# Output weights of a retention loaded during its last head, the next ConvFFN's norms set between the groups of that projection, and the output stored in pieces

**Trace summary.** The page is one execution under the profiler, slowest core; times in us unless marked ns, Lnnn a source line. Parts: engine busy times, 40 slices in busy tenths (PEclk is TensorE's granted clock), DMA queues, the critical chain, the costliest instruction groups (busy, mean ns, idle before and its releaser), DMA issues.

```text
span 2352.1 us, 36094 instructions; the slowest of 8 cores (2338.7 to 2352.1 us)
## 1 busy us (share of the span) xinstructions
PE 2076.6 (88%) x11533; PEld 987.9 (42%) x11533; DVE 1163.5 (49%) x1897; ACT 1116.4 (47%) x1717; POOL 812.5 (35%) x823
## 2 busy tenths in 40 slices
PE   4789999984969999999999988798988899999991
PEld 1334444441433444444444444455554344444440
DVE  2454545440336771598144354635363775179603
ACT  3546656561335543344332365466775454344420
POOL 3334343330332330354131145353582433045303
PEclk7899999996989999999999998899999999999996
DMA  9113121005114434244433323122121445324433
GB/s 279 43 28 46 19 37 19 2 1 108 54 54 76 77 71 87 40 81 88 84 54 46 50 37 46 28 42 33 26 36 28 72 74 95 66 46 79 73 65 143
DMA packets 62932, 142.83 MB, mean 61 GB/s; under 512 B 3872, under 2 KB 18464, under 8 KB 62752
## 3 DMA queue, kind: packets, MB, share of 16 engines
q0 software_dynamic: 44592, 106.05, 27.1%
q1 hardware_dynamic: 18160, 34.47, 4.5%
HBM read 238.16 MB, written 8.39 MB: 105 GB/s over the span
## 4 chain that ended last, share of the span: by engine, by line
PE 73%; DVE 9%; issue 6%; ACT 4%; DMA 3%; POOL 3%; SPq 1%; DVEq 0%; POOLq 0%; ACTq 0%
PE psum L983 20%; PE psum L992 13%; PE psum L699 5%; PE psum L1707 5%; PE psum L418 4%; PE psum L392 4%; PE psum L405 4%; PE psum L1734 3%; PE psum L1487 3%; PE psum L1695 3%; PE psum L1476 2%; DMA wout<-a_w_out 1%; PE psum L934 1%; DVE acc L1166 1%; DVE hbf L1129 1%
## 5 line engine op out<-in xcount | busy, mean ns | idle before, releaser
L983 PE MATMUL psum<-xnh,wu 128*128 128x512 bf16 x2816 | 615.9, 381 | 13.2 <-DMA wu<-w_up 7.1
L983 PEld LDWEIGHTS psum<-xnh,wu 128*128 128x128 bf16 x2816 | 275.8, 98 | 352.3 <-issue 26.8
L1787 ACT ACTIVATE pT<-psum 128x1024 bf16<-128x1024 f32 (+1 forms) x320 | 270.9, 897 | 143.8 <-PE psum L1695 140.5
L992 PE MATMUL psum<-mT,wd 128*128 128x512 bf16 x1408 | 319.1, 384 | 0.7 <-DMA wd<-w_down 0.7
L916 POOL TENSOR_TENSOR mT<-sgf,acc 128x1024 bf16<-128x1024 bf16 x88 | 192.9, 2192 | 350.8 <-DVE acc L1169 350.7
L1166 DVE SCALAR_TENSOR_TENSOR acc<-psum,small,acc 128x1023 f32<-128x1023 f32 x176 | 225.7, 1282 | 83.1 <-ACT acc L1073 73.6
L1073 ACT ACTIVATE acc<-psum,small 128x1022 f32<-128x1022 f32 (+1 forms) x176 | 209.3, 1201 | 81.5 <-PE psum L983 57.3
L1169 DVE SCALAR_TENSOR_TENSOR acc<-psum,small,acc 128x1022 f32<-128x1022 f32 x176 | 225.4, 1281 | 18.4
L992 PEld LDWEIGHTS psum<-mT,wd 128*128 128x128 bf16 x1408 | 139.0, 99 | 171.3 <-issue 9.9
L1707 PE MATMUL psum<-vaug,pT 128*128 128x129 bf16 x2176 | 193.2, 229 | 19.8 <-DVE of L1813 12.2
L1707 PEld LDWEIGHTS psum<-vaug,pT 128*128 128x128 bf16 x2176 | 137.8, 101 | 87.6 <-issue 72.6
(11 more groups left out here) (193 smaller groups left out, 2688.5 us busy)
## 6 DMA issues: line engine op xcount, KB each, us to landing
wu<-w_up POOLq DMA_DIRECT2D x88, 512.0 KB, 5.2
wd<-w_down POOLq DMA_DIRECT2D x32, 704.0 KB, 6.4
x<-xT SPq DMA_DIRECT2D x4, 2048.0 KB, 19.3
xs<-xT SPq DMA_DIRECT2D x4, 2048.0 KB, 9.0
ring<-b_w_q_blocks POOLq DMA_DIRECT2D x32, 256.0 KB, 3.8
outT<-x SPq DMA_DIRECT2D x4, 2048.0 KB, 15.3
ring<-b_w_out_blocks POOLq DMA_DIRECT2D x27, 256.0 KB, 3.8
wvg<-a_w_in POOLq DMA_DIRECT2D x6, 1024.0 KB, 11.9
```

The costliest lines, as they stand in the source:

```text
L983: m = pe.matmul(PS(bb + rr), lhsT=self.wu[ws][:, kc, j * 128:(j + 1) * 128], rhs=self.xnv(rr)[:, kc, :], start=(kc == 0), stop=(kc == 7))
L992: m = pe.matmul(PS(self.dbank(i)), lhsT=self.wd[dc % 2][:, k, :], rhs=self.mT[:, k, rr * 512:(rr + 1) * 512], start=(k == 0), stop=(k == 21))
L1787: act.activation(out=pT[s % 3][:, :, w:512], in_=psum[:, s % 2 * 1024:s % 2 * 1024 + 1024].rearrange("p (a b) -> p a b", a=2)[:, :, w:512] ...
```

**Old kernel.**

- median of 3 runs: 2352.78 us (2352.76 to 2604.24; the last is a disturbed run)
- profiled execution, its own time: 2353.8 us
- its span on the slowest core, from the first to the last instruction: 2352.1 us (core 6; the others 2338.7 to 2351.9)
- PE busy: 2076.6 us, 88% of the span
- DVE, ACT, POOL busy: 1163.5, 1116.4, 812.5 us
- granted TensorE clock, mean over the span: 0.945 of full speed

**Task.**

```python
h = retention(rms_norm(x, a_norm_pre), w_in, w_out);  x = x + rms_norm(h, a_norm_post)
h = conv_ffn(rms_norm(x, ffn_norm_pre[0]), ...);      x = x + rms_norm(h, ffn_norm_post[0])
kv = rms_norm(x, kv_norm) @ w_kv
h = diff_attention(rms_norm(x, b_norm_pre), kv, ...); x = x + rms_norm(h, b_norm_post)
h = conv_ffn(rms_norm(x, ffn_norm_pre[1]), ...);      x = x + rms_norm(h, ffn_norm_post[1])
# retention: 4 heads, 16 chunks of 128 tokens; out = (silu(g) * rms_norm(o)) @ w_out   (2048 x 1024)
# conv_ffn: up-projection to 2 x 2816, causal depthwise conv of width 3, silu(g) * u, down-projection
```

**Patch.** It has four parts, of which the second and the third belong to the boundary between W and F0.

1. `w_out` comes laid out in blocks of 128 output features. POOL loads it by three DMAs in its retention loop: blocks 0 to 3 after chunk 47, blocks 6 and 7 after chunk 52, blocks 4 and 5 after chunk 60, each over memory that the retention has done with by then. `A_end` is gone; W's engines wait for single events. The last four transposes stand behind W's first group (`last_turn`). `hbw` and `xs2` move to memory that is free earlier.
2. The norms of F0's ranges 0 and 1 go into W's ranges 2 and 3: ACT squares two chunks behind its work on each of the groups 0 to 3, PE adds them up behind each of these groups, and the root follows at group 5. DVE makes `xnh` of range 0 behind W's range 2.
3. W's range 3 is normed inside F0: its last statistic behind the first 8 matmuls of the up-projection, its multiplications on DVE between the taps of blocks 0 and 1, as F1 does it already. `F0.load_first` moves ahead of W's additions on POOL.
4. In F1's second half the last four groups of the down-projection go by range, (6,0), (7,0), (6,1), (7,1), and range 2's root is taken behind group 14. The output is stored in 8 pieces, ranges 1 and 0 whole, ranges 2 and 3 in three pieces each, each as soon as its chunks are added.

```diff
+    def load_wout(pool, i):
+        d0, d1 = ((0, 4), (6, 8), (4, 6))[i]
+        pool.dma_start(out=wout[:, d0:d1].rearrange("p a b c -> p a (b c)"), in_=a_w_out_r[d0:d1].rearrange("a p n -> p a n")).then_inc(*e_wo[i].inc("in"))
...
+            if i == 47:
+                pool.wait_ge(a_g.sem, a_g[47])
+                load_wout(pool, 0)
+            if i == 52:
+                pool.wait_ge(a_g.sem, a_g[51])
+                load_wout(pool, 1)
+            if i == 60:
+                pool.wait_ge(a_qk.sem, a_qk[15, 3])
+                load_wout(pool, 2)
...
+    def last_turn(pe):
         pe.wait_ge(a_ktok.sem, a_ktok[63])
         pe.wait_ge(a_yT.sem, a_yT[62])
-        ytr(63).then_inc(*a_tr.inc("last"))
+        pe.wait_ge(a_y.sem, a_y[63])
+        for ec in range(4):
+            m = pe.transpose(PS(7).bitcast(BF16)[:, ec * 128:(ec + 1) * 128], ybf[:, ec * 128:(ec + 1) * 128], ident_bf)
+        m.then_inc(*a_tr.inc("last"))
...
                 m.then_inc(*self.mm.inc((r, dc)))
+                if i == 0:
+                    last_turn(pe)
+                if i == 1:
+                    pe.wait_ge(a_yT.sem, a_yT[63])
                 if dc > 0:
                     self.pe_stat(pe, r, dc - 1)
-            self.pe_stat(pe, r, 7)
+                if r >= 2 and dc < 4:
+                    for c in (2 * dc, 2 * dc + 1):
+                        if (r, c) == (3, 0):
+                            pe.wait_ge(F0.ln.sem, F0.ln[0])
+                        F0.pe_stat(pe, (r - 2, c), 5, c == 0, c == 7)
+            if r < 3:
+                self.pe_stat(pe, r, 7)
...
                 act.activation(out=self.sq[i % 2], in_=PS(self.bank(r, dc)), func=AF.Square).then_inc(*self.s.inc((r, dc)))
+                if r >= 2 and dc < 4:
+                    if dc == 0:
+                        self.put_away(act, r - 2)
+                    for c in (2 * dc, 2 * dc + 1):
+                        F0.act_sq(act, (r - 2, c), xr[r - 2][:, c, :])
+                if r >= 2 and dc == 5:
+                    F0.act_rstd(act, r - 2)
...
+            return {30: 6, 31: 2}.get(r * 8 + dc, (r * 8 + dc) % 5)
...
+        def put_away(self, eng, r):
+            eng.wait_ge(self.xd.sem, self.xd[r, 5])
+            eng.wait_ge(self.xp.sem, self.xp[r, 7])
...
+        def dve_chunk(self, dve, r, c):
+            if c == 0:
+                dve.wait_ge(self.rs.sem, self.rs[r])
+                dve.wait_ge(e_xs2.sem, e_xs2[r])
+            dve.wait_ge(self.h.sem, self.h[r, c])
+            dve.tensor_tensor(out=self.hb[:, c, :], in0=self.hb[:, c, :], in1=self.rstd, op=ALU.mult).then_inc(*self.n.inc((r, c)))
+            if c % 3 == 2:
+                dve.wait_ge(self.n.sem, self.n[r, c])
+                dve.tensor_tensor(out=xr[r][:, c, :], in0=self.hb[:, c, :], in1=xs2[:, c, :], op=ALU.add).then_inc(*self.xd.inc((r, c)))
...
     def W_pool(pool):
-        A_end(pool)
-        for i in range(2):
-            pool.dma_start(out=wout[:, i * 8:(i + 1) * 8, :], in_=a_w_out[i * 1024:(i + 1) * 1024, :].rearrange("(c p) n -> p c n", p=128)).then_inc(*e_wo[i].inc("in"))
+        pool.wait_ge(a_g.sem, a_g[63])
+        F0.load_first(pool)
         for r in RNG:
-            pool.wait_ge(e_xs2.sem, e_xs2[r])
-            W.pool(pool, r, xs2)
+            W.pool(pool, r)
...
     def W_sp(sp):
-        A_end(sp)
+        sp.wait_ge(a_rot.sem, a_rot[15, 3, 1])
...
     def W_act(act):
-        A_end(act)
+        act.wait_ge(a_o.sem, a_o.total)
+        act.wait_ge(a_sTb.sem, a_sTb.total)
         act.preload_act_table_set("natural_log_exp_and_others")
...
     def W_dve(dve):
-        A_end(dve)
-        for r in RNG:
-            dve.wait_ge(e_xs2.sem, e_xs2[r])
-            W.dve(dve, r, xs2)
+        for r in range(3):
+            for c in range(8):
+                W.dve_chunk(dve, r, c)
+            if r == 2:
+                F0.dve_xn(dve, 0)
+        F0.dve_xn(dve, 1)
...
+            self.order = [self.groups, self.groups if prev is None else self.groups[:12] + [(6, 0), (7, 0), (6, 1), (7, 1)]]
...
-                            if self.first and (hf, fc, j, rr) == (0, 0, 0, 0):
-                                c3_pe_stat(pe, 7)
+                            if (hf, fc, j, rr) == (0, 0, 0, 0):
+                                if self.first:
+                                    c3_pe_stat(pe, 7)
+                                else:
+                                    W.pe_stat(pe, 3, 7)
...
+                    if self.first and (hf, i) == (1, 14):
+                        self.act_post(act, 1, 0)
...
-                    if self.first:
-                        for c in {(0, 0): range(4), (0, 1): (4, 5), (1, 0): (6, 7)}.get((fc, j), ()):
+                    for c in {(0, 0): range(4), (0, 1): (4, 5), (1, 0): (6, 7)}.get((fc, j), ()):
+                        if self.first:
                             C_dve_chunk(dve, c)
+                        else:
+                            W.dve_chunk(dve, 3, c)
...
+    PIECES = [(r, c0, c1) for r, cuts in ((1, (0, 8)), (0, (0, 8)), (2, (0, 3, 6, 8)), (3, (0, 3, 6, 8))) for c0, c1 in zip(cuts[:-1], cuts[1:])]
...
     def out_sp(sp):
-        F1.end(sp)
-        for r in RNG:
-            sp.dma_start(out=outT_v[:, :, r * 512:(r + 1) * 512], in_=xr[r]).then_inc(*e_out.inc(r))
-        sp.wait_ge(e_out.sem, e_out.total)
+        for n, (r, c0, c1) in enumerate(PIECES):
+            if c1 < 8 or c0 == 0:
+                sp.wait_ge(F1.xd.sem, F1.xd[r, 5 if c1 == 8 else c1 - 1])
+            sp.wait_ge(F1.xp.sem, F1.xp[r, 7 if c1 == 8 else c1 - 2])
+            sp.dma_start(out=outT_v[:, c0:c1, r * 512:(r + 1) * 512], in_=xr[r][:, c0:c1, :]).then_inc(*e_out[n].inc("out"))
+        for e in e_out:
+            sp.wait_ge(e.sem, e["out"])
...
```

**Outcome.** Faster: a run takes 2.4% less time than it did.

The changed kernel takes 2297.16 us (median; 2294.36 for the profiled execution), before 2352.77; the ratio is 0.9761, its 95% interval 0.9743 to 0.9778. Profiled once more, with runs of its own, it took 2296.27 (0.9749 to 0.978). In most series, of both kernels, some executions are disturbed and some per cent longer; medians hold them (this one too, 2296.03 without it), ratios leave them out. The forecast was 2298.

What follows compares the result with a forecast made beforehand. PE's matmuls were taken to set the end nearly everywhere, with `wout` in the chain; -38.9 - 32.9 + 23.2 + 6.4 + 9.9 - 22.6 = -54.9 took 2353.8 to 2298.9, 2298 for the median, range 2285 to 2314.

Steps and rivals of the forecast that it cites:

- (f): F1's second half and tail: earlier norm, a wait for `wd`, less left to store at the end; -22.6 in sum.
- The credit of 19.8: Behind the last addition: 4.2 of stores left instead of 24.0, as 512 KB remain instead of 8 MB.
- (a): W's head: W's first group follows the retention's last output at once, without waiting for `wout`; -38.9.
- (b): F0's head: the gap from W's end to the up-projection's full pace goes; -32.9.
- (c): W's ranges 2 and 3: PE waits eight times for F0's norm squares, queued on ACT behind scaling; +23.2.
- Rival 2: In W the squares run ahead on ACT and PE doesn't pause: 2272, chance 0.06.
- (d): W's ranges 2 and 3: the clock falls behind four of the eight new pauses, 1.6 each; +6.4.
- rival 1: All eight pauses in W, perhaps also the tail's, bring the clock down: 2304 to 2314, chance 0.22.
- (e): F0: a new wait for block 3 of `wu`, issued behind POOL's additions, 7.1 + 2.8; +9.9, bounds 5 and 12.
- Rivals 3 and 4: No F0 wait for `wu`, 2288, chance 0.05; clock stays down from range 2's first pause until F0, 2361, chance 0.02.
- Gives 32.9 and takes 39.5: Boundary of W and F0: the change's second part gains 32.9 at F0's head and costs 39.5 elsewhere.

Runs made afterwards that it cites:

- the second profiles: The changed kernel and the kernel before, each profiled once more without an edit; the changed one took 2296.27, the one before had 521.3 + 938.4 in the untouched stretches.
- paced_stores: Changed kernel with ranges 1 and 0 stored in 512 KB pieces, each released by a product of POOL: 2290.89 (0.9727 to 0.9752).
- whole_stores: Changed kernel with ranges 2 and 3 stored whole, 2 MB each, instead of in three pieces: 2297.11 (0.9733 to 0.9778).
- late_stats: Changed kernel with PE taking a group's two column sums behind the next group, ACT's order kept: 2270.91 (0.9638 to 0.9669).
- undo_norms: Changed kernel with F0's norms of ranges 0 and 1 back behind W and W's range 3 finished before F0: 2293.88 (0.9735 to 0.9766).
- tail_dve: Changed kernel with the last two additions of range 3 moved from POOL to DVE: 2293.79 (0.9728 to 0.9756).

**Why the prediction came out as it did.**

The median, 2297.16, is 0.8 from the forecast, the profiled execution, 2294.36, 4.5 below the sum's 2298.9. That it came so near is luck in part, as errors of both signs stand in it (in brackets by the second profiles): stretches that the change doesn't touch were 5.1 shorter (1.8), W and F0 together 4.7 shorter than worked out (3.1), and the tail with F1 4.6 longer (5.3), mostly by one step that was wrong.

**The step that failed** is (f)'s "Ranges 1 and 0 go out in F1's second half beside weight loads issued three blocks ahead: 0." Three blocks ahead didn't cover it: of the four blocks of `wu` issued between 2030 and 2070 the slowest took 10.0 to land, where the kernel's median is 5.4; PE stood 4.11 for it (2.4 to 4.4 on the eight cores), and the clock fell behind the pause, to 0.71 from 2055 to 2063. paced_stores takes 4.0 away. The prediction had named this as what would make it wrong.

**Within (f), the last piece was mis-sized**: 5.8 instead of 4.2, and not by the DMA. The piece landed in 2.8, under my 3.4. The 3.2 that I estimated from the Trainium skill (DMA: Bandwidth & Descriptors, section "Anatomy of one DMA") is 0.4 too long here; that section describes GpSimd's DMAs, and SP issues this one. It would also have lowered my sum by 0.2, not by 1.0, as it stands for the 3.4 alone. POOL's closing instruction ended the span; before, it lay under the 24.0 of stores, so no row showed it as a bound. The credit of 19.8 was nearly all from issuing ranges early, not from pieces, as whole_stores shows. The earlier norm (-4.96, as worked out) and the wait for `wd` (1.8 for 2.1) came as forecast.

**(a) and (b)**: -39.3 for -38.9 and -32.7 for -32.9. The slow head of W, which (a) counted as equal, cost 1.0 instead of 2.4 (4.65 for 3.62 here, 9.47 for 7.07 in the earlier trace rows); that lies in W's stretch. **(c)**: eight waits, 2.69 and 2.70 in the two groups 0, 1.77 in the six others, 16.0 in all as forecast. Rival 2 fell: the squares do stand behind the scaling, and late_stats shows that PE's place for the sums alone made the pause.

**(d)**: 4.5 on core 3 for 6.4. Three of its eight groups behind pauses were slow (5.30, 5.30 and 4.68 instead of 3.61); on cores 0 to 7 there were 3, 1, 2, 3, 2, 3, 3 and 1, 18 of 64. The Trainium skill (TensorE: Matmul & The Clock Gate, section "A second HAM failure mode: psum-queue depth-cycling") is right that such pauses let the clock fall, which the 1.26 ones of the earlier trace rows didn't show; but not all eight of a core did, 1 to 3 where I had taken four, so rival 1 fell.

**(e)**: 7.5 to 8.4 for 9.9, inside its bounds; the wait was 6.5 instead of 7.1, and the slow matmuls behind it are the rest. Rivals 3 and 4 fell with it and with (d).

**"Gives 32.9 and takes 39.5"** held in sign: undo_norms is 2.4 faster in the medians, which the overlapping intervals don't decide, and 3.8 in the two stretches (-27.6 and +23.8), for the 6.6 of the prediction. The 9.9 in it are the third part's, and undo_norms takes both parts back.

**What to carry to other kernels.**

Work that is moved under another stage's matmuls must also move in the order of the engine that waits for it: here one group's distance between a square on ACT and its sum on PE was worth 25 us, as much as the move itself brought (23.8). A 2 MB store that started 2 us ahead of a weight load took that load's slack here, though on another queue; released in pieces of 512 KB by events of the loop it didn't. And after a long tail is cut, look for what it covered: first the engine that finishes last, here POOL, whose closing instruction ended 5.57 behind its last addition.

**What the hardware showed that I had not expected.**

- POOL's closing instruction ends 5.56 or 5.57 behind POOL's last addition in the four kernels where I read it, before and whole_stores among them; DVE's took 2.57 in the changed kernel and 0.70 in tail_dve, SP's 0.01.
- 2 MB in one store landed in 6.9 when alone, 512 KB in 2.8: at the end of the program the fourfold size cost 4.1, of which POOL hid 2.7.
- The same pauses, with the same code, let the clock fall once on two cores and three times on four.
